# One layer of a hybrid decoder on Trainium2: prompt attention with scores as five one-pass products of split operands

## The chip, the cores and the metric

The kernel runs on one core of a Trainium2 chip. Its metric is device time in microseconds (us) for one launch, the median of several runs. The engines named below are PE (TensorE, with PEld for its weight loads), DVE (VectorE), ACT (ScalarE), POOL (GpSimd) and SP (SyncE, which issues transfers here). Each engine runs its own list of instructions in order; semaphores order the engines against each other.

## The reference

One inference step of a one-layer decoder trunk, in float32, for a prompt of 512 tokens and a group of 8 sequences with 8 new tokens each. A combined input projection feeds a state-space branch and a latent attention branch; the two are gated and merged, and a mixture of 32 experts follows. Only the attention of the prompt tokens is touched here: 8 heads, a key of 128 components per head plus 64 rotated components that all heads share.

```python
q = (rms_norm(q_a, p['mla_q_norm_g']) @ p['w_q_b']).reshape(b, t, MLA_HEADS, QK_NOPE + ROPE_DIM)
q_rope = rope(q[..., QK_NOPE:], pos)
...
s = (jnp.einsum('bqhr,bkr->bhqk', q_lat, c)
     + jnp.einsum('bqhp,bkp->bhqk', q_rope, kr)).astype(jnp.float32) * ATTN_SCALE
s = jnp.where(k_pos[None, :] <= q_pos[:, None], s, -jnp.inf)
pr = jax.nn.softmax(s, axis=-1).astype(c.dtype)
return jnp.einsum('bhqk,bkr->bqhr', pr, c)
```

## The kernel before

The kernel is written by hand as a row of stages: latents, prompt attention, sample attention, merge b, convolution, state-space scan, merge a, choice of experts, experts. Each stage is one block with a list of instructions per engine, and ends in a barrier of all engines. Nothing of the sample attention can start before the prompt attention has ended, apart from three units of cache rows that POOL fetches ahead at the start of the prompt attention. The change lies in `stage_prompt_attention` alone.

That stage first rotates the queries (into `q_rot`), transposes the key weights (`wkT`) and computes the values of all heads (`val`). Then it goes through 32 turns: turn i stands for head h = i // 4 and query block q = i % 4 of 128 queries. Block q sees the first n = 128(q+1) keys, so n is 128, 256, 384 and 512 in the four turns of a head. The work is pipelined over turns by the order in which it is written. In turn i each engine does, in this order:

- PE: the scores of turn i into a PSUM bank (L442, the 128 key components, and L443, the 64 rotated ones), the transposes of the probabilities of turn i-1 (L450, q+1 of them), the product with the values of turn i-2 (L459), and one of four parts of the preparation of the next head (L405 queries, L409 keys, L412 latent queries of the sample tokens, L417 transposes of the rotated queries).
- ACT: the copy of the transposed probabilities of turn i-1 out of PSUM (L496), the exponential of turn i (L504), and the copy of the part of the next head (L472, L473, L475, L477, L479, L480).
- DVE: reciprocal (L535) and scaling (L537) of the probabilities of turn i-1; then, once the scores of turn i have landed, the causal mask (L542), the row maximum (L544) and its negative (L546); then the copy of the output of turn i-2 (L551).

The last head (h = 7) has no preparation of a next one. DVE's two main pieces, in its own order:

```python
if 1 <= i <= n_steps:
    dve.wait_ge(expd, j + 1)
    dve.reciprocal(...); dve.tensor_scalar(prob[:, j % 2, 0:n], ...).then_inc(normed, 1)
if i < n_steps:
    dve.wait_ge(scored, i + 1)
    dve.tensor_tensor(diag, ...); dve.reduce_max(mx, ...); dve.tensor_scalar(neg, ...).then_inc(maxed, 1)
```

PE waits for `normed` of turn i-1 ahead of the transposes L450, for `expd` of turn i-2 ahead of the scores, and for `prep_out` (ACT's copies) ahead of each part and of a head's first scores. ACT waits for `pt_ready` (the transposes) ahead of L496 and for `maxed` ahead of L504.

Of the kernel before, what the change touches and what calls it, by code (L numbers as in the profile page):

```python
# [8 lines left out]
F32 = mybir.dt.float32  # L9
F32R = mybir.dt.float32r  # L10
I32 = mybir.dt.int32
U32 = mybir.dt.uint32
ALU = mybir.AluOpType
ACT = mybir.ActivationFunctionType
AX = mybir.AxisListType.X

P = 128
D = 1024
SEQ = 512
NSEQ, TS = 8, 8  # L20
NS = NSEQ * TS
T = SEQ + NS
# [6 lines left out]
HEADS, NOPE, ROPE, VH = 8, 128, 64, 128  # L29
# [15 lines left out]
ATT_SCALE = (NOPE + ROPE) ** -0.5  # L45
# [4 lines left out]
H2 = T // 2  # L50
# [14 lines left out]
K_CAUS = K_ONE + P  # L65
# [267 lines left out]
def stage_prompt_attention(nc, io, sb):  # L333

    with ExitStack() as ctx:
        sem = ctx.enter_context(signals(nc, "prompt_attention"))
# [2 lines left out]
        wkT = buf("wkT", [P, HEADS, KVL])  # L339
        q_rot = buf("q_rot", [P, NT, HEADS, ROPE])  # L340
        rt = [buf(f"qrt{i}", [P, HEADS, ROPE // 2]) for i in range(4)]
        qn_h = buf("qn_h", [P, 2, T])
        kn_h = buf("kn_h", [P, 2, SEQ])
        val = buf("val", [P, 4, HEADS, VH])
        qr_h = buf("qr_h", [ROPE, 2, SEQ])
        prob = buf("prob", [P, 2, SEQ])
        probT = buf("probT", [P, 2, 4, P])
        mx = buf("mx", [P, 2])
# [3 lines left out]
        K = sb.const  # L352
        ahead_in, q_put = sem("ahead_in"), sem("q_put")
        wk_ready, wk_out, rot_ready, rot_out, rot_vec = sem("wk_ready"), sem("wk_out"), sem("rot_ready"), sem("rot_out"), sem("rot_vec")
        prep_ready, prep_out = sem("prep_ready"), sem("prep_out")
        scored, maxed, vec, expd, normed = sem("scored"), sem("maxed"), sem("vec2"), sem("expd"), sem("normed")
        pt_ready, pt_out, pv_ready, pv_out, val_ready, val_out = (sem(n) for n in ("pt_ready", "pt_out", "pv_ready", "pv_out", "val_ready", "val_out"))
        w_val = sb.wkv[:].rearrange("p r (h d) -> p r h d", h=HEADS)[:, :, :, NOPE:NOPE + VH]
# [4 lines left out]
        with nc.Block() as block:  # L363
# [17 lines left out]
            def _(pe):  # L381
# [15 lines left out]
                def prep(h, part):  # L397

                    m = 4 * h + part
                    if m >= 1:  # L400
                        pe.wait_ge(prep_out, m)
                    if part == 0:
                        for piece in range(2):
                            for k in range(2):
                                mm = pe.matmul(banks[:, piece, 0:H2], wq[:, k, h * QH:h * QH + NOPE],  # L405
                                               sb.qnT[:, k, piece * H2:(piece + 1) * H2], start=(k == 0), stop=(k == 1))
                    elif part == 1:
                        for r in range(2):
                            mm = pe.matmul(banks[:, 0, :], sb.wkv[:, r, h * 256:h * 256 + NOPE], sb.cT[:, r, 0:SEQ], start=(r == 0), stop=(r == 1))  # L409
                    elif part == 2:  # L410
                        for r in range(2):
                            mm = pe.matmul(banks[:, 1, r * NS:(r + 1) * NS], wkT[:, h, r * P:(r + 1) * P], qn_h[:, h % 2, SEQ:T], start=True, stop=True)  # L412
                    else:
                        for i in range(NT):
                            n = ROWS[i]
                            o = banks[0:ROPE, 0, P * i:P * i + n] if i < 4 else banks[0:ROPE, 1, 0:n]
                            mm = pe.transpose(o, q_rot[0:n, i, h, :], K[0:n, K_ID:K_ID + n])  # L417
                    mm.then_inc(prep_ready, 1)

                for u in range(8):  # L420
# [13 lines left out]
                for i in range(n_steps + 2):  # L434
                    if i < n_steps:
                        h, q = step(i)
                        pe.wait_ge(prep_out, 4 * h + 4)
                        if i >= 2:
                            pe.wait_ge(expd, i - 1)
                        n = (q + 1) * P  # L440
                        o = banks[:, 2 + i % 2, 0:n]
                        pe.matmul(o, qn_h[:, h % 2, q * P:(q + 1) * P], kn_h[:, h % 2, 0:n], start=True, stop=False)  # L442
                        pe.matmul(o, qr_h[:, h % 2, q * P:(q + 1) * P], sb.krT[:, 0:n], start=False, stop=True).then_inc(scored, 1)  # L443
                    if 1 <= i <= n_steps:
                        j = i - 1
                        pe.wait_ge(normed, j + 1)
                        if j >= 2:
                            pe.wait_ge(pt_out, j - 1)
                        for k in range(step(j)[1] + 1):
                            mm = pe.transpose(banks[:, 4 + 3 * (j % 2), k * P:(k + 1) * P], prob[:, j % 2, k * P:(k + 1) * P], K[:, K_ID:K_ID + P])  # L450
                        mm.then_inc(pt_ready, 1)
                    if 2 <= i:
                        j = i - 2
                        h, q = step(j)
                        pe.wait_ge(pt_out, j + 1)
                        if j >= 2:
                            pe.wait_ge(pv_out, j - 1)
                        for k in range(q + 1):
                            mm = pe.matmul(banks[:, 5 + j % 2, 0:P], val[:, k, h, :], probT[:, j % 2, k, :], start=(k == 0), stop=(k == q))  # L459
                        mm.then_inc(pv_ready, 1)  # L460
                    if i < n_steps and step(i)[0] + 1 < HEADS:
                        prep(step(i)[0] + 1, step(i)[1])

            @block.scalar
            def _(act):
                def prep_copy(h, part):
                    m = 4 * h + part
                    act.wait_ge(prep_ready, m + 1)
                    if part == 0:
                        if h >= 2:  # L470
                            act.wait_ge(scored, 4 * h - 4)
                        act.activation(qn_h[:, h % 2, 0:H2], banks[:, 0, 0:H2], ACT.Copy)  # L472
                        ins = act.activation(qn_h[:, h % 2, H2:T], banks[:, 1, 0:H2], ACT.Copy)  # L473
                    elif part == 1:
                        ins = act.activation(kn_h[:, h % 2, :], banks[:, 0, :], ACT.Copy)  # L475
                    elif part == 2:
                        ins = act.activation(sb.qlS[:, :, :, h, :], banks[:, 1, 0:2 * NS].rearrange("p (r b t) -> p r b t", r=2, b=NSEQ), ACT.Copy)  # L477
                    else:
                        act.activation(qr_h[:, h % 2, :], banks[0:ROPE, 0, :], ACT.Copy)  # L479
                        ins = act.activation(sb.qrS[0:ROPE, :, h, :], banks[0:ROPE, 1, 0:NS].rearrange("p (b t) -> p b t", b=NSEQ), ACT.Copy)  # L480
                    ins.then_inc(prep_out, 1)

                for u in range(8):
                    i, half = divmod(u, 2)
                    act.wait_ge(val_ready, u + 1)
                    act.activation(val[:, i, 4 * half:4 * half + 4, :], banks[:, 2 + u % 4, :].rearrange("p (h v) -> p h v", h=4), ACT.Copy).then_inc(val_out, 1)
# [23 lines left out]
            def _(dve):  # L510
# [16 lines left out]
                for u in range(4):  # L527
                    dve.wait_ge(wk_ready, u + 1)
                    dve.tensor_copy(wkT[:, 2 * u:2 * u + 2, :], banks[:, 2 + u, :].rearrange("p (h r) -> p h r", h=2)).then_inc(wk_out, 1)
                for i in range(n_steps + 2):  # L530
                    if 1 <= i <= n_steps:
                        j = i - 1
                        n = (step(j)[1] + 1) * P
                        dve.wait_ge(expd, j + 1)
                        dve.reciprocal(den[:, j % 2:j % 2 + 1], den[:, j % 2:j % 2 + 1]).then_inc(vec, 1)  # L535
                        dve.wait_ge(vec, 3 * j + 3)
                        dve.tensor_scalar(prob[:, j % 2, 0:n], prob[:, j % 2, 0:n], den[:, j % 2:j % 2 + 1], None, ALU.mult).then_inc(normed, 1)  # L537
                    if i < n_steps:
                        q = step(i)[1]
                        dve.wait_ge(scored, i + 1)  # L540
                        diag = banks[:, 2 + i % 2, q * P:(q + 1) * P]
                        dve.tensor_tensor(diag, diag, K[:, K_CAUS:K_CAUS + P], ALU.add).then_inc(vec, 1)  # L542
                        dve.wait_ge(vec, 3 * i + 1)
                        dve.reduce_max(mx[:, i % 2:i % 2 + 1], banks[:, 2 + i % 2, 0:(q + 1) * P], AX).then_inc(vec, 1)  # L544
                        dve.wait_ge(vec, 3 * i + 2)
                        dve.tensor_scalar(neg[:, i % 2:i % 2 + 1], mx[:, i % 2:i % 2 + 1], -ATT_SCALE, None, ALU.mult).then_inc(maxed, 1)  # L546
                    if 2 <= i:
                        j = i - 2
                        h, q = step(j)
                        dve.wait_ge(pv_ready, j + 1)  # L550
                        dve.tensor_copy(sb.oT[:, h, q * P:(q + 1) * P], banks[:, 5 + j % 2, 0:P]).then_inc(pv_out, 1)  # L551


def stage_sample_attention(nc, io, sb):
# [2081 lines left out]
```

## Time and profile before

| what | value |
|---|---|
| median of 3 runs | 2597.01 us (2594.32 to 2598.78) |
| profiled execution, its time | 2604.68 us |
| profiled execution, its span | 2602.9 us |
| PE busy over the whole span | 92% |
| mean granted clock of PE | 0.946 |
| the 32 turns of the prompt attention | from 129.9 us of the span to about 252 us |
| one head of them in the steady state | 15.17 us |

A row of a grouped view gives the line, the engine, the operation, the names of the output and inputs, the shape and the count; behind the bar stand the busy time in us and the mean of one in ns, and then the idle time just before these instructions with what ended it. A row of the timeline gives the start in us, the length in us, engine and line; the bracket has the idle time before it. A float32 matmul shows as two PE instructions, so "x2" on L442 is one product. Durations of matmuls overlap their neighbours', so the distance between starts is what a matmul takes from PE.

### The profile page before, as it was taken

The page shows a single profiled execution, that of the slowest core. Times are in us where ns is not written, and L with a number is a line of the kernel's source. Part 1 is how long each engine was busy: PE and PEld are TensorE (multiplying, and loading weights), DVE is VectorE, ACT ScalarE, POOL GpSimd, SP SyncE. Part 2 cuts the span into 40 slices and gives each one's busy share as a digit, 9 for nine tenths or more (in the row PEclk, how much of TensorE's full clock was granted, in tenths as well). Part 3 has the DMA queues.
Part 4 walks back from the last instruction along what each step waited for, and adds up shares of the span by engine and source line. Part 5 has one row for each costly group of instructions (what it writes and reads, how often), then busy time and mean ns, then how long its engine had stood idle before and what let it go on. Part 6 is the DMA issues. An engine that isn't in the chain of part 4 may idle for free. (4 is left out here: it accounts for less than half of the span.)

```text
span 2602.9 us, 38413 instructions
## 1 busy us (share of the span) xinstructions
PE 2404.9 (92%) x14463; PEld 1889.6 (73%) x14463; DVE 1838.8 (71%) x2099; ACT 1325.8 (51%) x1410; POOL 463.4 (18%) x372
## 2 busy tenths in 40 slices
PE   8798999989969999979898999999999999999993
PEld 5355677989944544479777788888888888888883
DVE  0345776247756665634456899999999999999997
ACT  0243224223234543432233777777777777777774
POOL 0000330000022322200013422222112221122221
PEclk9899998989978988989997999999999999999997
DMA  4101782322142343042354999999999999999995
GB/s 152 72 1 43 287 295 82 81 71 82 49 146 61 95 132 93 6 114 82 142 174 134 364 402 395 389 380 381 386 377 384 371 379 383 388 384 376 377 374 179
DMA packets 248575, 589.80 MB, mean 227 GB/s; under 512 B 28880, under 2 KB 120272, under 8 KB 243984
## 3 DMA queue, kind: packets, MB, share of 16 engines
q1 hardware_dynamic: 231432, 512.62, 53.8%
q0 software_dynamic: 17024, 75.53, 9.5%
q8 instruction: 83, 1.36, 0.2%
q14 instruction: 36, 0.29, 0.0%
HBM read 551.77 MB, written 36.32 MB: 226 GB/s over the span
## 5 line engine op out<-in xcount | busy, mean ns | idle before, releaser
L2418 DVE TENSOR_TENSOR w_lo<-w_raw,w_hi 128x2048 fp32r<-128x2048 f32 x291 | 660.2, 2289 | 56.1 <-ACT w_hi L2368 54.5
L2368 ACT ACTIVATE w_hi<-w_raw 128x2048 fp32r<-128x2048 f32 x288 | 550.2, 1916 | 130.4 <-PE banks L2311 118.7
L2311 PE MATMUL banks<-w_hi,x_hi 128*128 128x512 f32 x1024 | 319.9, 394 | 2.1 <-DVEq L2457 2.1
L2311 PE MATMUL banks<-w_lo,x_hi 128*128 128x512 f32 x1024 | 316.9, 391 | 0.0
L2311 PE MATMUL banks<-w_hi,x_lo 128*128 128x512 f32 x1024 | 316.3, 390 | 0.0
L2418 DVE TENSOR_TENSOR w_lo<-mergedT,w_hi 128x2048 fp32r<-128x2048 f32 x96 | 220.0, 2292 | 40.0 <-ACT w_hi L2368 39.8
L2311 PEld LDWEIGHTS banks<-w_hi,x_lo 128*128 128x128 f32 x1024 | 192.8, 188 | 41.0
L2311 PEld LDWEIGHTS banks<-w_lo,x_hi 128*128 128x128 f32 x1024 | 192.8, 188 | 40.9
L2311 PEld LDWEIGHTS banks<-w_hi,x_hi 128*128 128x128 f32 x1024 | 190.5, 189 | 40.0 <-DVEq L2457 2.1
L2271 POOL DMA_INDIRECT y_sum<-xT,to_row x32 | 50.9, 1590 | 845.6 <-ACT xT L2400 845.6
L2368 ACT ACTIVATE w_hi<-mergedT 128x2048 fp32r<-128x2048 f32 x96 | 183.8, 1915 | 34.0 <-PE banks L2311 30.5
L2311 PE MATMUL banks<-w_hi,h_hi 128*128 128x512 f32 x512 | 158.5, 391 | 0.0
L2311 PE MATMUL banks<-w_hi,h_lo 128*128 128x512 f32 x512 | 158.0, 390 | 0.0
L2311 PE MATMUL banks<-w_lo,h_hi 128*128 128x512 f32 x512 | 157.7, 389 | 0.0
L1452 PE MATMUL banks<-wz,xT 128*128 128x512 f32 (+1 forms) x320 | 147.8, 616 | 0.9 <-ACT zs L1567 0.9
L1452 PEld LDWEIGHTS banks<-wz,xT 128*128 128x128 f32 (+1 forms) x320 | 58.6, 188 | 76.3 <-issue 75.9
L2311 PEld LDWEIGHTS banks<-w_lo,h_hi 128*128 128x128 f32 x512 | 96.1, 188 | 20.8
L2311 PEld LDWEIGHTS banks<-w_hi,h_hi 128*128 128x128 f32 x512 | 96.0, 188 | 20.8 <-DVE w_lo L2418 0.3
L2311 PEld LDWEIGHTS banks<-w_hi,h_lo 128*128 128x128 f32 x512 | 96.1, 188 | 20.0
L1390 POOL TENSOR_TENSOR xdt<-xs_t,dt 128x512 f32<-128x512 f32 (+1 forms) x20 | 26.1, 1304 | 427.2 <-ACT xs_t L1557 427.2
L1034 PE MATMUL banks_a<-part_hi_a,w_mhi_a 128*128 128x288 f32 x384 | 83.2, 298 | 14.5 <-DVE w_mlo_a L1070 14.5
L1070 DVE TENSOR_TENSOR w_mlo_a<-w_raw_a,w_mhi_a 128x1024 fp32r<-128x1024 f32 x24 | 29.4, 1225 | 85.0 <-ACT w_mhi_a L1044 85.0
(470 smaller groups left out, 4627.7 us busy)
## 6 DMA issues: line engine op xcount, KB each, us to landing
w_raw<-in_exp_w_gu SPq DMA_DIRECT2D x196, 1024.0 KB, 9.4
w_raw<-in_exp_w_down SPq DMA_DIRECT2D x96, 1024.0 KB, 7.0
mergedT<-in_exp_w_gu SPq DMA_DIRECT2D x64, 1024.0 KB, 9.1
mergedT<-in_exp_w_down SPq DMA_DIRECT2D x32, 1024.0 KB, 10.0
w_x<-in_w_in SPq DMA_DIRECT2D x11, 1024.0 KB, 5.3
out<-h SPq DMA_DIRECT2D x20, 512.0 KB, 2.6
wz<-in_w_in SPq DMA_DIRECT2D x4, 2048.0 KB, 11.2
dec<-acs_rows SPq DMA_DIRECT2D x16, 512.0 KB, 4.0
```

Of the source, the lines that this page charges most:

```text
L1034: mm = pe.matmul(bank_of(u)[:, piece], wp[:, u % NW, k, :], part[:, piece * H2:(piece + 1) * H2], start=(k == 0 and wp is w_hi and n == 0) ...
L1070: dve.tensor_tensor(w_lo[:, u % NW], w_raw[:, u % NR], w_hi[:, u % NW].bitcast(F32), ALU.subtract).then_inc(w_low, 1)
L1390: ins = pool.tensor_tensor(heads(o[0:n, k % 2], n), x, f[:, g * HG:(g + 1) * HG].unsqueeze(2).broadcast_to((n, HG, PD)), ALU.mult)
L1452: mm = pe.matmul(banks[0:n, 7, :], sb.xT[:, q, P * i:P * i + n], wz[:, g % 2, q, :], start=(q == 0), stop=(q == KD - 1))
L2271: pool.indirect_dma_start(out=io.y_sum, out_offset=bass.IndirectOffsetOnAxis(ap=to_row[:, par, :].bitcast(U32), axis=0), in_=y_out, in_off ...
L2311: mm = pe.matmul(banks[:, bank + c, :], x[:, k, :], part[:, s % NHI, j, c * 512:(c + 1) * 512], start=start, stop=last)
L2368: act.activation(w_hi[:, s % NHI], raw(s, par), ACT.Copy).then_inc(hi_ready, 1)
L2418: dve.tensor_tensor(w_lo[:, s % NHI], raw(s, par), w_hi[:, s % NHI].bitcast(F32), ALU.subtract).then_inc(lo_ready, 1)
```

## The change

The queries and keys of the prompt are split into a high part in the one-pass type float32r (`q_hi`, `k_hi`, a copy by ACT) and the rest (`q_lo`, `k_lo`, a subtraction by DVE). The scores are then five one-pass products in place of two float32 ones. The rotated queries' high and low parts stand on top of each other on 128 partitions (`qr_two`), against the rotated keys' high part on both halves and their low part on both halves (`kr_hi`, `kr_lo`, made once). DVE gets these subtractions as `prep_rest`: the rest of part 0 at the end of its turn q = 1, that of part 1 in turn 2, that of part 2 in turn 3 (the code takes `step(i - 1)`), and PE waits for each ahead of the next part. In DVE's turn, mask, maximum and negative of turn i are moved ahead of reciprocal and scaling of turn i-1. The parts 2 and 3 of the preparation change places, a head's first scores wait for `prep_low` (DVE) in place of `prep_out`, and `val` moves onto `mergedT`, a buffer that is free at this time.

```diff
         elif part == 2: / else:      (PE: the q_rot transposes are now part 2, the latent queries part 3)
...
                     m = 4 * h + part
                     if m >= 1:
                         pe.wait_ge(prep_out, m)
+                        pe.wait_ge(prep_low, 3 * h + part)
...
-                        pe.wait_ge(prep_out, 4 * h + 4)
+                        pe.wait_ge(prep_low, 3 * h + 3)
+                        pe.wait_ge(kr_low, 2)
                         if i >= 2:
                             pe.wait_ge(expd, i - 1)
                         n = (q + 1) * P
-                        pe.matmul(o, qn_h[:, h % 2, q * P:(q + 1) * P], kn_h[:, h % 2, 0:n], start=True, stop=False)
-                        pe.matmul(o, qr_h[:, h % 2, q * P:(q + 1) * P], sb.krT[:, 0:n], start=False, stop=True).then_inc(scored, 1)
+                        pe.matmul(o, q_hi[:, h % 2, at], k_hi[:, h % 2, 0:n], start=True, stop=False)
+                        pe.matmul(o, q_hi[:, h % 2, at], k_lo[:, h % 2, 0:n], start=False, stop=False)
+                        pe.matmul(o, q_lo[:, h % 2, at], k_hi[:, h % 2, 0:n], start=False, stop=False)
+                        pe.matmul(o, qr_two[:, h % 2, at], kr_hi[:, 0:n], start=False, stop=False)
+                        pe.matmul(o, qr_two[:, h % 2, at], kr_lo[:, 0:n], start=False, stop=True).then_inc(scored, 1)
...
-                        act.activation(qn_h[:, h % 2, 0:H2], banks[:, 0, 0:H2], ACT.Copy)
-                        ins = act.activation(qn_h[:, h % 2, H2:T], banks[:, 1, 0:H2], ACT.Copy)
+                        act.activation(q_hi[:, h % 2, 0:H2], banks[:, 0, 0:H2], ACT.Copy)
+                        act.activation(q_hi[:, h % 2, H2:SEQ], banks[:, 1, 0:SEQ - H2], ACT.Copy)
+                        ins = act.activation(q_new[:, h % 2, :], banks[:, 1, SEQ - H2:H2], ACT.Copy)
...
+                for a in range(2):
+                    act.activation(kr_hi[a * ROPE:(a + 1) * ROPE], sb.krT[:, 0:SEQ], ACT.Copy).then_inc(kr_high, 1)
...
+                def prep_rest(h, part):
+                    dve.wait_ge(prep_out, 4 * h + part + 1)
+                    if part == 0:
+                        dve.tensor_tensor(q_lo[:, h % 2, 0:H2], banks[:, 0, 0:H2], q_hi[:, h % 2, 0:H2].bitcast(F32), ALU.subtract)
+                        ins = dve.tensor_tensor(q_lo[:, h % 2, H2:SEQ], banks[:, 1, 0:SEQ - H2], q_hi[:, h % 2, H2:SEQ].bitcast(F32), ALU.subtract)
+                    elif part == 1:
+                        ins = dve.tensor_tensor(k_lo[:, h % 2, :], banks[:, 0, :], k_hi[:, h % 2, :].bitcast(F32), ALU.subtract)
+                    else:
+                        ins = dve.tensor_tensor(qr_two[ROPE:2 * ROPE, h % 2, :], banks[0:ROPE, 0, :], qr_two[0:ROPE, h % 2, :].bitcast(F32), ALU.subtract)
+                    ins.then_inc(prep_low, 1)
+
+                dve.wait_ge(kr_high, 2)
+                for a in range(2):
+                    dve.tensor_tensor(kr_lo[a * ROPE:(a + 1) * ROPE], sb.krT[:, 0:SEQ], kr_hi[0:ROPE].bitcast(F32), ALU.subtract).then_inc(kr_low, 1)
+                for part in range(3):
+                    prep_rest(0, part)
                 for i in range(n_steps + 2):
+                    if i < n_steps:
+                        q = step(i)[1]
+                        dve.wait_ge(scored, i + 1)
+                        (mask, maximum and negative of turn i, as before; the negative also waits for expd)
                     if 1 <= i <= n_steps:
                         (reciprocal and scaling of turn i-1, as before)
-                    if i < n_steps:
-                        (mask, maximum and negative of turn i)
                     if 2 <= i:
                         (output copy of turn i-2, as before)
+                    if 1 <= i <= n_steps:
+                        h, q = step(i - 1)
+                        if h + 1 < HEADS and q < 3:
+                            prep_rest(h + 1, q)
```

## Rows read from the trace of the kernel before

**Rows 1.** Busy time by stretch, one steady head: us, engines (instructions), PE clock, DMA.

```profile
190.29:205.46 15.17, 14.01 (x67) 8.79 (x67) 6.96 (x25) 6.18 (x18) 0.00 (x0) 1.00 0.00 1
```

**Rows 2.** Timeline of PE over the turns of that steady head.

```profile
187.52 0.55 PE L450 MATMUL banks<-const,prob 128*128 128x128 f32 x3
...
188.35 0.77 PE L417 MATMUL banks<-const,q_rot 128*64 128x128 f32 x5
...
190.29 0.49 PE L442 MATMUL banks<-kn_h,qn_h 128*128 128x128 f32 x2 [1.17 <-ACT qrS L480]
...
191.13 0.66 PE L450 MATMUL banks<-const,prob 128*128 128x128 f32 x4
...
194.23 0.59 PE L442 MATMUL banks<-kn_h,qn_h 128*128 128x256 f32 x2
...
195.39 0.33 PE L450 MATMUL banks<-const,prob 128*128 128x128 f32 x1
...
196.44 1.88 PE L409 MATMUL banks<-cT,wkv 128*128 128x512 f32 x4
...
198.16 0.81 PE L442 MATMUL banks<-kn_h,qn_h 128*128 128x384 f32 x2
...
199.74 0.44 PE L450 MATMUL banks<-const,prob 128*128 128x128 f32 x2
...
200.24 0.56 PE L412 MATMUL banks<-qn_h,wkT 128*128 128x64 f32 x4
...
200.63 1.08 PE L442 MATMUL banks<-kn_h,qn_h 128*128 128x512 f32 x2
```

**Rows 3.** Timeline of DVE in the same stretch.

```profile
188.69 0.15 DVE L546 TENSOR_SCALAR neg<-mx 128x1 f32<-128x1 f32 x1
188.76 0.28 DVE L551 COPY oT<-banks 128x128 f32<-128x128 f32 x1
...
189.69 0.16 DVE L535 RECIPROCAL den<-den 128x1 f32<-128x1 f32 x1 [0.65 <-ACT prob L504]
189.88 0.49 DVE L537 TENSOR_SCALAR prob<-prob,den 128x512 f32<-128x512 f32 x1
...
196.65 0.29 DVE L551 COPY oT<-banks 128x128 f32<-128x128 f32 x1 [0.21 <-PE banks L459]
```

**Rows 4.** Groups of instructions by line and shape, DVE, over the 32 turns.

```profile
L542 DVE TENSOR_TENSOR banks<-banks,const 128x128 f32<-128x128 f32 x32 | 9.6, 300 | 62.7 <-PE banks L443 62.7
...
L544 DVE TENSOR_REDUCE mx<-banks 128x1 f32<-128x512 f32 x8 | 5.5, 691 | 0.3
...
L544 DVE TENSOR_REDUCE mx<-banks 128x1 f32<-128x128 f32 x8 | 2.3, 291 | 0.3
L537 DVE TENSOR_SCALAR prob<-prob,den 128x128 f32<-128x128 f32 x8 | 2.3, 287 | 0.3
```

**Rows 5.** Chain that ended last, a stretch of one-pass products in the experts stage.

```profile
1479.60 17.72 PE banks L2311 x78
```

**Rows 6.** Groups by line and shape: a subtraction from PSUM into float32r.

```profile
L2422 DVE TENSOR_TENSOR h_lo<-banks,h_hi 128x512 fp32r<-128x512 f32 x64 | 44.0, 687 | 0.1
```

**Rows 7.** Timeline: the queries' part (L405) in turn 0 of two heads.

```profile
130.71 3.90 PE L405 MATMUL banks<-qnT,wq 128*128 128x288 f32 x8
...
192.29 2.11 PE L405 MATMUL banks<-qnT,wq 128*128 128x288 f32 x8
```

**Rows 8.** Busy time by stretch before and after two falls of the granted clock.

```profile
128.00:130.00 2.00, 0.89 (x6) 0.59 (x7) 0.00 (x0) 1.09 (x4) 0.00 (x0) 1.00 0.00 0
130.00:132.00 2.00, 2.00 (x7) 1.48 (x8) 0.74 (x3) 1.40 (x3) 0.00 (x0) 0.73 0.00 0
...
246.00:248.00 2.00, 1.00 (x5) 1.00 (x6) 0.65 (x2) 0.23 (x2) 0.00 (x0) 0.74 0.00 0
```

**Rows 9.** Timeline at the last turn: DVE's scaling and the transposes behind it.

```profile
246.46 0.49 DVE L537 TENSOR_SCALAR prob<-prob,den 128x512 f32<-128x512 f32 x1
...
247.00 1.11 PE L450 MATMUL banks<-const,prob 128*128 128x128 f32 x4 [1.82 <-DVE prob L537]
```

More of the change, by code:

```diff
@@ L341, in stage_prompt_attention @@
         rt = [buf(f"qrt{i}", [P, HEADS, ROPE // 2]) for i in range(4)]
[L342 to L345, printed above, removed]
+        split = lambda n, s: ctx.enter_context(nc.sbuf_tensor(n, s, F32R))
+        q_hi, q_lo, k_hi, k_lo = (split(n, [P, 2, SEQ]) for n in ("q_hi", "q_lo", "k_hi", "k_lo"))
+        q_new = buf("q_new", [P, 2, NS])
+        val = sb.mergedT[:].rearrange("p k t -> p (k t)")[:, 0:4 * HEADS * VH].rearrange("p (i h v) -> p i h v", i=4, h=HEADS)
+        qr_two = split("qr_two", [2 * ROPE, 2, SEQ])
+        kr_hi, kr_lo = split("kr_hi", [2 * ROPE, SEQ]), split("kr_lo", [2 * ROPE, SEQ])
         prob = buf("prob", [P, 2, SEQ])
@@ L354, in stage_prompt_attention @@
         wk_ready, wk_out, rot_ready, rot_out, rot_vec = sem("wk_ready"), sem("wk_out"), sem("rot_ready"), sem("rot_out"), sem("rot_vec")
-        prep_ready, prep_out = sem("prep_ready"), sem("prep_out")
+        prep_ready, prep_out, prep_low = sem("prep_ready"), sem("prep_out"), sem("prep_low")
+        kr_high, kr_low = sem("kr_high"), sem("kr_low")
         scored, maxed, vec, expd, normed = sem("scored"), sem("maxed"), sem("vec2"), sem("expd"), sem("normed")
@@ L410, in prep @@
                     elif part == 2:
-                        for r in range(2):
-                            mm = pe.matmul(banks[:, 1, r * NS:(r + 1) * NS], wkT[:, h, r * P:(r + 1) * P], qn_h[:, h % 2, SEQ:T], start=True, stop=True)
-                    else:
                         for i in range(NT):
@@ L417, in prep @@
                             mm = pe.transpose(o, q_rot[0:n, i, h, :], K[0:n, K_ID:K_ID + n])
+                    else:
+                        for r in range(2):
+                            mm = pe.matmul(banks[:, 1, r * NS:(r + 1) * NS], wkT[:, h, r * P:(r + 1) * P], q_new[:, h % 2, :], start=True, stop=True)
                     mm.then_inc(prep_ready, 1)
@@ L440, in _ @@
                         n = (q + 1) * P
-                        o = banks[:, 2 + i % 2, 0:n]
-                        pe.matmul(o, qn_h[:, h % 2, q * P:(q + 1) * P], kn_h[:, h % 2, 0:n], start=True, stop=False)
-                        pe.matmul(o, qr_h[:, h % 2, q * P:(q + 1) * P], sb.krT[:, 0:n], start=False, stop=True).then_inc(scored, 1)
+                        o, at = banks[:, 2 + i % 2, 0:n], slice(q * P, (q + 1) * P)
+                        pe.matmul(o, q_hi[:, h % 2, at], k_hi[:, h % 2, 0:n], start=True, stop=False)
[3 more added lines that the diff above has]
+                        pe.matmul(o, qr_two[:, h % 2, at], kr_lo[:, 0:n], start=False, stop=True).then_inc(scored, 1)
                     if 1 <= i <= n_steps:
@@ L471, in prep_copy @@
                             act.wait_ge(scored, 4 * h - 4)
-                        act.activation(qn_h[:, h % 2, 0:H2], banks[:, 0, 0:H2], ACT.Copy)
-                        ins = act.activation(qn_h[:, h % 2, H2:T], banks[:, 1, 0:H2], ACT.Copy)
+                        act.activation(q_hi[:, h % 2, 0:H2], banks[:, 0, 0:H2], ACT.Copy)
+                        act.activation(q_hi[:, h % 2, H2:SEQ], banks[:, 1, 0:SEQ - H2], ACT.Copy)
+                        ins = act.activation(q_new[:, h % 2, :], banks[:, 1, SEQ - H2:H2], ACT.Copy)
                     elif part == 1:
-                        ins = act.activation(kn_h[:, h % 2, :], banks[:, 0, :], ACT.Copy)
+                        ins = act.activation(k_hi[:, h % 2, :], banks[:, 0, :], ACT.Copy)
                     elif part == 2:
+                        act.activation(qr_two[0:ROPE, h % 2, :], banks[0:ROPE, 0, :], ACT.Copy)
+                        ins = act.activation(sb.qrS[0:ROPE, :, h, :], banks[0:ROPE, 1, 0:NS].rearrange("p (b t) -> p b t", b=NSEQ), ACT.Copy)
+                    else:
                         ins = act.activation(sb.qlS[:, :, :, h, :], banks[:, 1, 0:2 * NS].rearrange("p (r b t) -> p r b t", r=2, b=NSEQ), ACT.Copy)
-                    else:
-                        act.activation(qr_h[:, h % 2, :], banks[0:ROPE, 0, :], ACT.Copy)
-                        ins = act.activation(sb.qrS[0:ROPE, :, h, :], banks[0:ROPE, 1, 0:NS].rearrange("p (b t) -> p b t", b=NSEQ), ACT.Copy)
                     ins.then_inc(prep_out, 1)
+                for a in range(2):
+                    act.activation(kr_hi[a * ROPE:(a + 1) * ROPE], sb.krT[:, 0:SEQ], ACT.Copy).then_inc(kr_high, 1)
                 for u in range(8):
@@ L529, in _ @@
                     dve.tensor_copy(wkT[:, 2 * u:2 * u + 2, :], banks[:, 2 + u, :].rearrange("p (h r) -> p h r", h=2)).then_inc(wk_out, 1)
-                for i in range(n_steps + 2):
+                def prep_rest(h, part):
[5 more added lines that the diff above has]
+                        ins = dve.tensor_tensor(k_lo[:, h % 2, :], banks[:, 0, :], k_hi[:, h % 2, :].bitcast(F32), ALU.subtract)
+                    else:
+                        ins = dve.tensor_tensor(qr_two[ROPE:2 * ROPE, h % 2, :], banks[0:ROPE, 0, :], qr_two[0:ROPE, h % 2, :].bitcast(F32), ALU.subtract)
[5 more added lines that the diff above has]
+                    prep_rest(0, part)
+                for i in range(n_steps + 2):
+                    if i < n_steps:
+                        q = step(i)[1]
+                        dve.wait_ge(scored, i + 1)
+                        diag = banks[:, 2 + i % 2, q * P:(q + 1) * P]
+                        dve.tensor_tensor(diag, diag, K[:, K_CAUS:K_CAUS + P], ALU.add).then_inc(vec, 1)
+                        dve.wait_ge(vec, 2 * i + max(i - 1, 0) + 1)
+                        dve.reduce_max(mx[:, i % 2:i % 2 + 1], banks[:, 2 + i % 2, 0:(q + 1) * P], AX).then_inc(vec, 1)
+                        dve.wait_ge(vec, 2 * i + max(i - 1, 0) + 2)
+                        if i >= 2:
+                            dve.wait_ge(expd, i - 1)
+                        dve.tensor_scalar(neg[:, i % 2:i % 2 + 1], mx[:, i % 2:i % 2 + 1], -ATT_SCALE, None, ALU.mult).then_inc(maxed, 1)
                     if 1 <= i <= n_steps:
@@ L535, in _ @@
                         dve.reciprocal(den[:, j % 2:j % 2 + 1], den[:, j % 2:j % 2 + 1]).then_inc(vec, 1)
-                        dve.wait_ge(vec, 3 * j + 3)
+                        dve.wait_ge(vec, min(2 * j + 4, 2 * n_steps) + j + 1)
                         dve.tensor_scalar(prob[:, j % 2, 0:n], prob[:, j % 2, 0:n], den[:, j % 2:j % 2 + 1], None, ALU.mult).then_inc(normed, 1)
-                    if i < n_steps:
[L539 to L546, printed above, removed]
                     if 2 <= i:
```

## The prediction

> **What bounds the kernel now.** I read the stretch before anything else, because the change touches one stage that ends in a barrier: what the stage gains or loses goes to the end in full, unless a transfer was waiting behind it. I first took the busy time by stretch for one steady head [rows 1]. The reader sees that PE is busy for 14.01 of 15.17 us at full clock (1.00, the 2.4 GHz level), while DVE and ACT are busy for less than half. So the turns are bound by PE, and the missing 1.2 us are one gap: in the timeline of PE [rows 2] the scores of turn 0 start at 190.29 after 1.17 us in which PE waited for ACT's copy L480. No transfer is near. Then I took PE's timeline and set marks in it: T(q), the start of the transposes in turn q. They stand at 187.52, 191.13, 195.39 and 199.74, and since a head repeats after 15.17 the next T(3) is at 202.69. From mark to mark that is 3.6 (3 to 0), 4.3 (0 to 1), 4.4 (1 to 2) and 2.95 (2 to 3). Last I looked at what DVE does and waits for: its mask waits 62.7 us in total for the scores [rows 4], so DVE is early in every turn and has scaled turn i-1 before the scores of turn i land. That is what lets PE go from scores to transposes without a gap: in [rows 2] T(3) at 187.52 to T(0) has no idle but that before L442.
>
> **The products.** The old scores take, from their start to T: 0.84 at n = 128 (190.29 to 191.13), 1.16 at 256 (194.23 to 195.39), 1.58 at 384 (198.16 to 199.74) and 2.06 at 512 (200.63 to 202.69), 5.64 in a head [rows 2]. For one-pass products the chain shows 78 of 512 columns in 17.72 us, 0.227 each [rows 5]. At 128 columns there is no such row. The lower bound is a quarter of 0.227, 0.057; the upper is 0.13 or so if the load of 128 weight columns sets the pace. The nearest row is the latent queries' part, four instructions with 128 weight columns that stream only 64: 200.24 to 200.63, 0.10 each [rows 2]. I take 0.11 at 128, 0.12 at 256, 0.18 at 384 and 0.227 at 512. Five of them are 0.54, 0.60, 0.88 and 1.14, together 3.16. PE's own work falls by 2.5 us in a head; the bounds of the short ones move this by 0.3.
>
> The Trainium skill ("TensorE: Matmul & The Clock Gate", section "LDWEIGHTS (loading the stationary operand)") says that a weight load takes its columns over 1.2 GHz, so 0.107 us for 128 columns however few columns are streamed; that speaks against one-pass products of short blocks, and by streaming alone the sum would be 0.3 us lower in a head. The 0.10 in the row agrees with it.
>
> **The order on DVE.** This is the part that decides. PE's list is scores(i), then transposes(i-1), which wait for the scaling of i-1. That scaling now stands behind mask, maximum and negative of turn i, which wait for scores(i). So PE idles in every turn from the end of the scores until DVE has gone through five instructions. From mask to T: mask 0.34 with its step [rows 4], maximum 0.29 at 128 and 0.69 at 512 [rows 4], so 0.42 and 0.56 between, each with 0.04 to the next; negative 0.07 to the next start (188.69 to 188.76), reciprocal 0.19 (189.69 to 189.88) [rows 3]; scaling of the turn before, 0.29 at 128 [rows 4] and 0.49 at 512 [rows 3], so 0.35 and 0.42 between; and 0.05 to PE (246.46 + 0.49 to 247.00) [rows 9]. In turns 0 to 3 that is 1.48, 1.41, 1.60 and 1.81, together 6.3. Ahead of it lies the landing of the scores: four starts, the length of the last (0.24 to 0.40) and 0.04, so 0.71, 0.81, 1.09 and 1.35 from their start to the mask.
>
> **The rests.** DVE makes the low parts in turns 1, 2 and 3, behind the copy of oT, and PE's next part waits for each (`prep_low`), with the next scores queued behind. A rest of 512 columns is 0.69 [rows 6]; that of the queries is two pieces, 0.8. The oT copy starts 1.26 after T(1) (196.65 against 195.39) [rows 2, 3] and takes 0.29; in turns 2 and 3 it follows PE's product with the values at once, 0.2 after the part's old start. The ends of the rests are then 2.35, 1.70 and 2.01 after T in turns 1, 2, 3, where PE was ready at 1.05 (196.44), 0.50 (200.24) and 0.83 (188.35).
>
> One head, from mark to mark (start of the part, its length, landing of the scores, mask to T):
> - T(0) to T(1): 1.16 (192.29, [rows 7]) + 1.94 + 0.81 + 1.41 = 5.3
> - T(1) to T(2): 2.40 + 1.72 + 1.09 + 1.60 = 6.8
> - T(2) to T(3): 1.75 + 0.55 (five transposes of 0.11) + 1.35 + 1.81 = 5.5
> - T(3) to T(0): 2.05 + 0.39 + 0.71 + 1.48 = 4.6
>
> That makes 22.2 in place of 15.17, although PE has 2.5 less to do and the gap ahead of L442 is gone (the next scores hang on a rest made earlier): +7.05, in the seven heads that prepare another, 49.3. In the last head nothing is prepared; the same sums without parts and rests (1.16, 1.05, 0.50 for the start) give 3.4, 3.7, 3.7 and 2.6 (13.4) against 15.17 less its parts and gap (10.4): +3. Before the first turn the rests of head 0 lie in series with PE's parts: 0.8 + 0.69 + 0.69, less the latent queries' part and copy that moves out of the way, +1.4. ACT does two short copies more; it is busy for 6.18 of 15.17 [rows 1], so these cost nothing, and if its cover were gone they would be 0.3 us in a head. The rotated keys' split lies under 20 us in which DVE has nothing to do. `val` in another buffer and the two parts that change places cost nothing in themselves. Sum: +53.7, so 2650.7 for the median (the profiled execution, 2604.68, would come to 2658).
>
> **The clock.** In the new turns PE works 12.2 of 22.2 us, and between the scores of turn 2 and T(0) about 4 of 12, in pieces with gaps of 1.2 to 2.0 us. The trace shows two falls to the lower level in or next to this stage. In 128 to 130 PE was busy 0.89 of 2 us, and in the next 2 us the clock is 0.73 of full; at the last turn, a gap of 1.82 us [rows 9] stands at the fall in 246 to 248, 0.74 [rows 8]. Both came after less idle than a new head holds. What it costs shows in the queries' part: 3.90 at the low clock, 2.11 at the full one [rows 7], +1.8; the transposes and value products ahead of it double likewise (1.16, +1), and scores and parts of turns 2 and 3 add up to 2 more. If it falls once in a head and comes back in the long work of turn 0, the bounds are 1.8 and 4.8; I take 3.5, for seven heads 24.5, and 2 for the last. Forecast: 2597.0 + 53.7 + 26.5 = 2677.
>
> [...]
>
> **Rivals.**
> 1. The clock holds. For it: a gap of 1.17 in every head before, and clock 1.00 in all steady heads [rows 1, 2]. Against it: two falls at less idle. 2651.
> 2. The clock stays low through whole heads: most of PE's work on the path (about 9 of 12 us) doubles, +9 to 10 in each of seven heads in place of 3.5. 2597 + 54 + 68 = 2719, at the most. Against it: 3.7 us of unbroken work in turn 0 brought it back within about 3.4 us at 134.
> 3. Faster: the wait for the scaling is covered. Then a head gains the 2.5 of the products and the 1.2 of the gap, 3.7 in each of eight, 29.6 less 1.4: 2569. It decides if mask to T fits into work that PE still has between scores(i) and transposes(i-1). The list of PE has none there, so only a DVE far faster than in [rows 3, 4] would do.
> 4. The change does nothing that can be measured: the stalls of 6.3 in a head shrink to the 3.7 gained, with the rests hidden. That needs both terms wrong by half.
>
> **How the numbers follow.** Forecast (clock falls once a head) 0.62, its own range 2662 to 2700; rival 1 0.24, rival 2 0.07, rival 3 0.04, rival 4 0.03. The range reaches to rival 1, with 11 below it for the bounds of products (2 to 3), steps between engines (a tenth per turn, 3) and rests, and above to 2705: 2640 to 2705. A difference under 0.2% (5 us) is about what a measurement can't tell from none. Faster 0.04, same 0.03, slower 0.93.
>
> **What would show it.** In the changed profile the transposes must show idle time released by DVE's scaling, about 1.5 us in each of 32 turns; the scaling must start behind the negative of the next turn; parts L405, L409 and the rotated transposes must wait for the low-part subtractions in two or three turns of a head; a head must take 22 us at clock 1.00, or some 26 with a clock near 0.8; five products of 512 columns must take 1.14. The forecast is wrong if PE finds work in these gaps, if the rests end ahead of PE's part, or if the granted clock stays at 1.00.

## The result and the profile after

The changed kernel takes 2690.18 us (median of 4 runs, 2683.7 to 2690.46) against 2597.9 us before (4 runs, 2594.32 to 2604.14). The ratio is 1.0347, with a 95% interval of 1.0321 to 1.0372: slower by 3.5%. The profiled execution took 2690.06 us, with a span of 2688.3.

Where the time went shows in PE's timeline. Here is one head of the changed kernel from T(0) to T(0), with its start us, length, line and, in the bracket, the idle time before it and what ended it. T(q), the start of the transposes in turn q, is now L458.

```profile
186.29 1.11 PE L458 MATMUL banks<-const,prob 128*128 128x128 f32 x4 [1.50 <-DVE prob L575]
...
188.48 3.12 PE L409 MATMUL banks<-qnT,wq 128*128 128x288 f32 x8
...
191.22 0.50 PE L447 MATMUL banks<-k_hi,q_hi 128*128 128x256 f32 x1
...
193.62 0.33 PE L458 MATMUL banks<-const,prob 128*128 128x128 f32 x1 [1.43 <-DVE prob L575]
...
195.99 1.96 PE L413 MATMUL banks<-cT,wkv 128*128 128x512 f32 x4 [1.14 <-DVE q_lo L545]
...
200.46 0.44 PE L458 MATMUL banks<-const,prob 128*128 128x128 f32 x2 [1.63 <-DVE prob L575]
...
202.19 0.77 PE L418 MATMUL banks<-const,q_rot 128*64 128x128 f32 x5 [1.07 <-DVE k_lo L547]
...
206.16 0.55 PE L458 MATMUL banks<-const,prob 128*128 128x128 f32 x3 [1.83 <-DVE prob L575]
...
208.35 1.09 PE L421 MATMUL banks<-q_new,wkT 128*128 128x64 f32 x4 [1.19 <-DVE qr_two L549]
...
212.00 1.11 PE L458 MATMUL banks<-const,prob 128*128 128x128 f32 x4 [1.50 <-DVE prob L575]
```

Two kinds of wait are new. The transposes, which stood without a gap in [rows 2], wait 1.4 to 1.8 us for DVE's scaling in every turn, and the parts L413, L418 and L421 wait 1.1 to 1.2 us for the subtraction of the rest. The gap of 1.17 ahead of a head's first scores [rows 2] is gone: L447 carries no idle time. The same stretch on DVE shows why the scaling is late. These are mask, maximum, negative, reciprocal and scaling of one turn:

```profile
192.23 0.30 DVE L562 TENSOR_TENSOR banks<-banks,const 128x128 f32<-128x128 f32 x1 [3.21 <-PE banks L451]
192.56 0.42 DVE L564 TENSOR_REDUCE mx<-banks 128x1 f32<-128x256 f32 x1
193.02 0.15 DVE L568 TENSOR_SCALAR neg<-mx 128x1 f32<-128x1 f32 x1
193.09 0.15 DVE L573 RECIPROCAL den<-den 128x1 f32<-128x1 f32 x1
193.28 0.29 DVE L575 TENSOR_SCALAR prob<-prob,den 128x128 f32<-128x128 f32 x1
```

DVE is idle for 3.21 us until the scores land, and only then works off the maximum of this turn and, behind it, the scaling of the last one, whose exponential had long been done. The list of waits over the 32 turns has the sums (us in total, times, longest):

```profile
DVE banks L562 <- PE banks L451: 90.9, 32, 4.7
...
PE banks L458 <- DVE prob L575: 51.2, 32, 1.8
...
PE banks L421 <- DVE qr_two L549: 9.9, 8, 1.6
...
PE banks L418 <- DVE k_lo L547: 7.5, 7, 1.1
PE banks L413 <- DVE q_lo L545: 7.2, 7, 1.1
```

PE waits 51.2 us for the scaling and 24.6 us for the three rests. The busy time by stretch (length, PE, PEld, DVE, ACT, POOL, then PE's granted clock) is to be read beside [rows 1]:

```profile
160.00:190.00 30.00, 20.20 (x75) 14.87 (x75) 9.00 (x29) 6.13 (x19) 0.00 (x0) 0.67 0.00 0
190.00:220.00 30.00, 18.89 (x82) 14.24 (x80) 9.88 (x33) 6.90 (x22) 0.00 (x0) 0.82 0.00 1
```

The clock, 1.00 in the steady heads before, is 0.67 and 0.82 here. In windows of 1 us it is at one of its two levels nearly throughout: between 157.57 and 321.16 it falls six times, once in each head, and the first five falls last about 17 and about 10 us by turns. One of the long falls begins in 173 to 174, behind the transposes of turn 2 (T(2) is at 172.42), and ends in 190 to 191, in the queries' part of the next turn 0:

```profile
173.00:174.00 1.00, 0.08 (x1) 0.00 (x0) 0.88 (x2) 0.84 (x3) 0.00 (x0) 0.72 0.00 0
...
190.00:191.00 1.00, 1.00 (x5) 0.75 (x4) 0.00 (x0) 0.00 (x0) 0.00 (x0) 0.74 0.00 0
```

The short ones begin one turn later, behind T(3) (207 to 208, with T(3) at 206.16). So PE's busy time of about two thirds overstates its work: part of it is the same work at the lower level of 1.2 GHz, as the queries' part (3.12 here, 2.11 in [rows 7]) and the four transposes (1.11 here, 0.66 in [rows 2]) show.

From T(0) to T(0), the heads of the changed kernel take 28.7, 25.7, 28.8, 25.7, 28.9 and 25.8 us, 27.3 in the mean, against 15.17. The sample attention starts at 342.5 us of the span in place of 251.95, 90.5 later. About 5 of these us are gone again at the first product of the experts, in the stage that chooses them (1487.0 against 1401.8, 85.2 later); the profiled execution of before was itself 7 above its median, and the medians are 92 apart. I did not follow these 5 us further.

### The profile page after: what moved, and what is told of

Its sections match the earlier page's. It is cut to its first block and busy times, and to the rows that moved or that the text cites. A ratio compares the mean times of both kernels' runs of the same rounds, so it can differ in the third digit from the quotient of the medians.

```text
span 2688.3 us, 38583 instructions
## 1 busy us (share of the span) xinstructions
PE 2418.2 (90%) x14495; PEld 1913.8 (71%) x14495; DVE 1855.3 (69%) x2133; ACT 1325.9 (49%) x1420; POOL 463.6 (17%) x372
## 5 line engine op out<-in xcount | busy, mean ns | idle before, releaser
L1103 DVE TENSOR_TENSOR w_mlo_a<-w_raw_a,w_mhi_a 128x1024 fp32r<-128x1024 f32 x24 | 29.4, 1225 | 85.2 <-ACT w_mhi_a L1077 85.2
## 6 DMA issues: line engine op xcount, KB each, us to landing
wz<-in_w_in SPq DMA_DIRECT2D x4, 2048.0 KB, 10.5
```

The costliest lines, as they stand in the source:

```text
L1103: dve.tensor_tensor(w_lo[:, u % NW], w_raw[:, u % NR], w_hi[:, u % NW].bitcast(F32), ALU.subtract).then_inc(w_low, 1)
```

## The experiments

In all tables and texts "before" is the kernel before, run on the same chip on the same occasion; a ratio stands with its 95% interval. The first four kernels and the last four ran on different chips, so kernels from the two groups are compared by their ratios.

| kernel | median us | before | ratio |
|---|---|---|---|
| order_back | 2615.93 | 2598.56 | 1.007 [1.0047, 1.0094] |
| order_only | 2693.99 | 2598.56 | 1.0365 [1.0348, 1.0382] |
| fill4 | 2664.89 | 2598.56 | 1.0244 [1.0225, 1.0263] |
| rests_out | 2659.52 | 2598.56 | 1.0231 [1.0210, 1.0251] |
| fill6 | 2662.26 | 2601.4 | 1.0234 [1.0203, 1.0266] |
| products_alone | 2585.93 | 2601.4 | 0.9939 [0.9923, 0.9955] |
| rest_early | 2604.92 | 2601.4 | 1.0012 [0.9996, 1.0028] |
| spread | 2590.25 | 2601.4 | 0.9961 [0.9946, 0.9977] |

**order_back: the change with DVE's old order.**

```diff
 for i in range(n_steps + 2):
+    if 1 <= i <= n_steps:
+        (reciprocal and scaling of turn i-1)
     if i < n_steps:
         (mask, maximum and negative of turn i)
-    if 1 <= i <= n_steps:
-        (reciprocal and scaling of turn i-1)
     (copy of oT, then the rest, as in the change)
```

> The changed kernel with DVE's old order: reciprocal and scaling of turn i-1 ahead of mask, maximum and negative of turn i; the five products and the rests stay. My theory (the order is the main cost): the 51 us in which PE waits for the scaling go, the parts still wait for the rests (which now stand behind the negative), a head falls from 25.7 to about 15.9 us, and the clock stays up: 2600, between 2592 and 2612. Rival (the rests and their waits are the main cost, the order is a detail): it stays above 2670.

Measured 2615.93: of the 92 us, 74 are gone by this edit alone, so the order is the main cost and the rival falls. The time is 4 above my range. PE's timeline shows what is left, with no wait at L458 in the steady heads:

```profile
154.73 0.27 PE L458 MATMUL banks<-const,prob 128*128 128x128 f32 x1
154.84 1.05 PE L467 MATMUL banks<-probT,mergedT 128*128 128x128 f32 x8
157.03 1.96 PE L413 MATMUL banks<-cT,wkv 128*128 128x512 f32 x4 [1.14 <-DVE q_lo L545]
...
161.93 0.77 PE L418 MATMUL banks<-const,q_rot 128*64 128x128 f32 x5 [1.62 <-DVE k_lo L547]
...
166.37 0.63 PE L421 MATMUL banks<-q_new,wkT 128*128 128x64 f32 x4 [1.54 <-DVE qr_two L549]
```

The three waits for the rests are 4.3 us in a head. A head at the full clock takes 16.33 (151.07 to 167.40), near the 15.9 of the expectation. Two of the six heads are like this; the other four take 17.3 to 17.6, since with these gaps too the clock falls (0.94 in 160 to 220). I had counted on a clock that holds.

**order_only: the kernel before with the new order on DVE, and nothing else.**

```diff
 (kernel before)
+    (mask, maximum and negative of turn i, waits renumbered)
     (reciprocal and scaling of turn i-1)
-    (mask, maximum and negative of turn i)
```

> The kernel before with the new order on DVE alone, two float32 products, no rests. My theory: PE waits for the scaling in all 32 turns; old landing plus mask to transposes is 12.4 us in a head where the scores alone took 5.6, so +6.5 us in each of 8 heads, and the clock falls in the gaps, +10 to +26: 2660 to 2675. Rival (the order costs nothing by itself, since the products and rests make the new waits): within 5 us of before.

Measured 2693.99, as slow as the whole change without any of its products or rests: the rival is out. That the two totals agree so closely is chance, since this kernel has the dearer scores and no rests. The time is 19 above my upper figure. PE's timeline in one of its heads:

```profile
193.80 0.44 PE L450 MATMUL banks<-const,prob 128*128 128x128 f32 x2 [1.63 <-DVE prob L548]
194.07 0.39 PE L459 MATMUL banks<-probT,val 128*128 128x128 f32 x2
194.29 0.88 PE L412 MATMUL banks<-qn_h,wkT 128*128 128x64 f32 x4
194.97 2.02 PE L442 MATMUL banks<-kn_h,qn_h 128*128 128x512 f32 x2
196.91 2.07 PE L443 MATMUL banks<-krT,qr_h 64*128 64x512 f32 x2
200.82 0.90 PE L450 MATMUL banks<-const,prob 128*128 128x128 f32 x3 [1.83 <-DVE prob L548]
```

The waits are those of the change, 1.63 and 1.83. But the clock falls within L412, and the float32 scores of turn 3 then run at the low level: 2.02 where [rows 2] has 1.08. The old scores of turn 3 take 2.06 us at the full clock and the new ones 1.14 by the prediction, so a low clock costs the old ones more (an estimate from these figures), and six heads take 27.1 us in the mean (153.84 to 316.17).

**fill4 and fill6: idle products in the gap.** They are of no use and have no place in a kernel; they only keep PE at work.

```diff
                     if 1 <= i <= n_steps:
                         j = i - 1
+                        if j >= 2:
+                            pe.wait_ge(pt_out, j - 1)
+                        for _ in range(4):          # 6 in fill6
+                            pe.matmul(banks[:, 4 + 3 * (j % 2), 0:P], K[:, K_ID:K_ID + P], K[:, K_ID:K_ID + P], start=True, stop=True)
                         pe.wait_ge(normed, j + 1)
```

> The changed kernel with four float32 products of 128 columns of no use on PE in every turn, between the scores and the wait for the scaling, into the bank that the transposes overwrite. They take 0.85 us at the full clock and fit into the gap. Theory (the clock's fall is a third of the loss): the granted clock stays near 1.00 in the stage and the kernel gets 20 to 30 us faster though PE does more: 2660 to 2670. Rival (the gaps alone cost, the clock is a reading without price): the same or up to 15 us slower than the changed kernel, 2690 to 2705.

> As fill4 with six idle products in a turn, 1.28 us at the full clock where the gap is 1.43 to 1.83. Theory: with the clock held a head takes the 22.2 us of the prediction's sum and the kernel 2651 to 2657, some 8 to 12 us faster than with four. Rival (four had already given back all that the clock cost, the rest is the waits): 2663 or more, since PE only has more to do.

With four, PE has more to do, the waits for the rests stay, and the kernel is 25 us faster than the change (2664.89, inside the range): the fall of the clock has a price of its own. Six came to 2662.26, not to 2651 to 2657, and by the ratios that is no clear difference from four. The trace says why. One head kept the full clock throughout, the next did not:

```profile
178.21 0.66 PE L464 MATMUL banks<-const,prob 128*128 128x128 f32 x4
...
183.50 0.33 PE L464 MATMUL banks<-const,prob 128*128 128x128 f32 x1
...
190.32 0.44 PE L464 MATMUL banks<-const,prob 128*128 128x128 f32 x2 [0.30 <-DVE prob L581]
...
196.03 0.55 PE L464 MATMUL banks<-const,prob 128*128 128x128 f32 x3 [0.49 <-DVE prob L581]
...
199.30 2.87 PE L457 MATMUL banks<-const 128*128 128x128 f32 x12
201.96 0.91 PE L464 MATMUL banks<-const,prob 128*128 128x128 f32 x4
```

From T(0) at 178.21 the marks are 5.29, 6.82 and 5.71 apart. The clock falls behind the waits for the rests, which the idle products don't fill, and the twelve instructions (six products) of turn 0, 1.50 elsewhere, take 2.87 and push T(0) to 201.96. The four heads behind it take 24.0 to 24.1, with one such fall in each. In the head before this one, T(0) to T(0) is 22.71 (155.50 to 178.21): that is what a head of the change costs at the full clock. The idle products did not lengthen it: in fill4, with two thirds of them, the four distances between marks at the full clock are 5.30, 6.83, 5.70 and 4.87, again 22.7. So neither theory of fill6 is right as written: the sum for the held clock is confirmed, but six products don't hold it.

**rests_out: the rests left out.** The subtractions of heads 2 to 7 are not made, and nothing waits for them.

```diff
-                        if h + 1 < HEADS and q < 3:
+                        if h + 1 < 2 and q < 3:
                             prep_rest(h + 1, q)
-    pe.wait_ge(prep_low, 3 * h + part)
+    pe.wait_ge(prep_low, min(3 * h + part, 6))       # and the same ahead of the scores
```

> The changed kernel with the low parts left out for heads 2 to 7 (the products read the low parts of heads 0 and 1 again): no subtraction and no wait for one in these heads. Theory: PE's parts in turns 1, 2 and 3 start 1.35, 1.25 and 1.2 us earlier in six heads, 3.8 in a head, -23 us, and some more from the clock: 2655 to 2667. Rival (DVE's rests are hidden behind the wait for the scaling anyway): within 5 us of the changed kernel.

Measured 2659.52, 31 below the change, inside the range. PE still waits for the scaling exactly as long, 51.2 us in 32 turns as in the change:

```profile
PE banks L458 <- DVE prob L575: 51.2, 32, 1.8
```

Its waits for the rests fell from 24.6 us to 4.3. The rests add their waits to those of the order; they do not hide behind them.

**products_alone: DVE's old order and the rests left out** (both edits above). The products read the low parts of heads 0 and 1 in all later heads.

> DVE's old order, and the low parts left out for heads 2 to 7 (the products read those of heads 0 and 1 again): what the five products bring when neither the order nor the rests stand in the way. The prediction's price for that is 3.7 us in a head, 2569, if PE were the bound throughout. I expect less: from the landing of turn 3's scores through negative, exponential and scaling to T(0) are 4.2 us, PE has 2.9 us of work there, so 1.3 of the 3.7 come back as a wait: 2579, between 2573 and 2587. Rival (PE's saved passes are worth nothing, since weight loads or DVE set the pace): 2595 or more.

Measured 2585.93, inside the range, ratio 0.9939: this is what the five one-pass products are worth, with the gap ahead of a head's first scores gone, about 15 us. A head takes 12.72 (186.44 to 199.16), 2.45 less than before. It is not 3.7 less mainly because T(0) now waits for the chain behind the scores of turn 3:

```profile
186.44 0.66 PE L458 MATMUL banks<-const,prob 128*128 128x128 f32 x4 [0.76 <-DVE prob L564]
...
199.16 0.66 PE L458 MATMUL banks<-const,prob 128*128 128x128 f32 x4 [0.78 <-DVE prob L564]
```

That is 0.8 of the missing 1.25 us. T(3) waits for the same chain: the last score product of turn 3 starts 0.50 before it in place of 0.23, and DVE's scaling ends 0.06 before it. That makes about 1.0; I did not find the rest.

**rest_early: order_back with the rests ahead of the copy of oT.**

```diff
     (negative of turn i)
+    if 1 <= i <= n_steps: prep_rest(h + 1, q), as in the change
     (copy of oT of turn i-2)
-    if 1 <= i <= n_steps: prep_rest(h + 1, q)
```

> order_back with the rests ahead of the copy of oT on DVE. PE's next part waits for a rest, nobody near waits for oT: 0.3 us less in each of three turns of seven heads, -6 us against order_back: 2610. Rival (the wait for PE's values product sets the time of the rest in no turn): the same as order_back.

Measured 2604.92; by the ratios (1.0012 against 1.007) it gains about 15 us on order_back, not 6. At the full clock a head falls from 16.33 to 15.57 (147.63 to 163.20), which in seven heads is 5 of them, near the expectation. The granted clock says where the others come from: it is 1.00 from 160 to 250 us of the span, where order_back has 0.91 to 0.94. The waits of L413 and L418 fell together from 21.3 to 16.3 us (2.1 less for the first, 2.9 for the second), that of L421 stayed at 11.0 in the sum, though at the full clock it is shorter too (1.34 for 1.54), and between 160 and 250 the clock no longer fell.

**spread: the rests where DVE has time.**

```diff
     (reciprocal and scaling of turn i-1)
+    if 1 <= i <= n_steps and q of turn i-1 < 2: prep_rest(h + 1, q)
     (mask, maximum and negative of turn i)
+    if 1 <= i <= n_steps and q of turn i-1 == 2: prep_rest(h + 1, q)
     (copy of oT of turn i-2)
...
-    pe.wait_ge(prep_low, 3 * h + part)
+    pe.wait_ge(prep_low, 3 * h + min(part, 2))
...
-    pe.wait_ge(prep_low, 3 * h + 3)
+    pe.wait_ge(prep_low, 3 * h + 2)
     (three products of q_hi, q_lo, k_hi, k_lo)
+    pe.wait_ge(prep_low, 3 * h + 3)
     (two products of qr_two)
```

> DVE's old order, with the rests of parts 0 and 1 in the time in which DVE waits for the scores (ahead of the mask), that of part 2 behind the negative and ahead of oT; the latent queries' part no longer waits for a rest, and only the last two products of a turn wait for the rotated queries' rest. Theory (the rests cost only by their place): a head of about 14.2 to 15 us, 2590 to 2602, level with the kernel before. Rival (the rests ahead of the mask delay the exponential, and with it the next transposes, as much as they give): like order_back, 2612 or more.

Measured 2590.25, ratio 0.9961 with an interval below 1: faster than both kernels, though by only 0.4% against the one before, with every term of the computation in place. One head, 13.55 us (183.78 to 197.33) where I expected 14.2 to 15, has these waits:

```profile
183.78 0.66 PE L459 MATMUL banks<-const,prob 128*128 128x128 f32 x4 [0.47 <-DVE prob L565]
...
188.80 1.96 PE L413 MATMUL banks<-cT,wkv 128*128 128x512 f32 x4 [0.15 <-DVE q_lo L546]
...
192.26 0.77 PE L418 MATMUL banks<-const,q_rot 128*64 128x128 f32 x5 [0.18 <-DVE k_lo L548]
...
196.41 0.33 PE L451 MATMUL banks<-kr_hi,qr_two 128*128 128x128 f32 x1 [0.17 <-DVE qr_two L550]
...
197.33 0.66 PE L459 MATMUL banks<-const,prob 128*128 128x128 f32 x4 [0.48 <-DVE prob L565]
```

The waits for the rests fall from 3.4 us in a head of the change to 0.5, and the clock stays at 1.00:

```profile
160.00:190.00 30.00, 27.62 (x159) 21.21 (x158) 19.14 (x62) 13.75 (x44) 0.00 (x0) 1.00 0.00 1
```

The sample attention starts at 238.8, 13 us earlier than before. DVE is now busy for 19.1 of 30 us.

## Why the prediction was right

The forecast was 2677 with a range of 2640 to 2705; measured were 2690. The mechanism is the one named: the order makes PE wait, the rests add to it, and the clock falls about once in a head. The clock's term is too small.

- **The order on DVE.** Mask to T was worked out as 1.48, 1.41, 1.60 and 1.81; in the profile after, from 192.23 to 193.62 it is 1.39 in turn 1. The wait at the transposes is 51.2 us in 32 turns, 1.6 each, where I wrote about 1.5. order_back takes it away and 74 us with it; order_only puts it into the kernel before and reproduces the loss.
- **The rests.** PE's parts were to wait in turns 1, 2 and 3, by 1.35, 1.25 and 1.2 us; they wait 1.14, 1.07 and 1.19. rests_out gives 31 us back: 20 of the waits (24.6 to 4.3), and the clock is higher (0.83 in 160 to 190, where the change has 0.67).
- **One head from mark to mark.** Predicted for the held clock were 5.3, 6.8, 5.5 and 4.6. fill6 shows 5.29, 6.82 and 5.71 at the full clock, fill4 4.87 for the last, and the undisturbed head is 22.7 in place of 22.2, so 7.5 more than before in place of 7.05.
- **The products.** Five in place of two were to save 2.5 us of PE's time in a head, and the gap another 1.2. products_alone has 2.45 of these 3.7, as its own expectation said, mostly because a chain over DVE and ACT comes to light. The price at 128 columns was taken at 0.11 from start to start; order_back has 0.11 to 0.12 between the last four such products, so not the streamed columns but the load of the weights sets the pace there, as the rows in the last section show.
- **The clock** is the term that was mis-sized. I took 3.5 us in each of seven heads and 2 in the last, 26.5. The heads of the change are 27.3 in the mean, which is 4.6 above the 22.7 without a fall. The picture was right: one fall in a head, and the first five of the six end in the long work of turn 0. A fall lies across T(0), so its price is read from the three distances that it touches. The long one from 173 makes T(2) to T(0) to T(1) 7.27, 6.60 and 7.33 where the full clock has 5.7, 4.87 and 5.3: 5.3 us, above my bounds of 1.8 to 4.8. The short one from 207 makes the last two 5.84 and 8.12: 3.8 us. My 3.5 was the price of a short one; three of the six are long. The last head takes 16.5 from T(0) to its last transposes in place of 10.4, 6.1 more where I had 5.
- **The sum.** Up to T(0) of turn 4, 12.0 us were lost (157.57 against 145.6, by [rows 2] three heads of 15.17 before 191.13); six heads lose 72.6, the last 6.1, together 90.7. Predicted were 80.2. Of the difference of 10.5 in these six heads and the last, the clock has 6.6 in the six, the waits 2.8, and the last head 1.1. Up to T(0) of turn 4 the forecast had 12.0 too (7.05, 1.4 and 3.5), but there its agreement is partly luck: the clock falls four times in that stretch (behind 132, 139, 146 and 153), where one fall was counted.
- **The rivals.** A held clock (2651) does not occur in the change; that it would have been near 2651 follows from the 22.7 of fill4 and fill6, but no kernel here held it throughout. The clock stayed low through no whole head (2719). The faster rival needed the wait to be covered; order_only rules it out. Without the order its direction is right and its size is not: it had 28 us for the products, and products_alone gains 15.

The Trainium skill ("TensorE: Matmul & The Clock Gate", section "HAM oscillation — how this bites in real kernels") describes bursts of matmuls with DMA waits of about 3 to 5 us between them, after each of which the next burst starts cold. The gaps here are shorter, 1.07 to 1.83 us in a head, so that case is not this one, and the trace agrees only in part: the clock falls once in every head (0.67 to 0.83 of full over 30 us), but most of the gaps pass without a fall.

## What to carry to other kernels

When a pipelined engine serves two turns at once, look at what the bound engine waits for next, and do that first; work for a later consumer belongs behind it, even if its input is ready at the same time. A result that is already possible must not stand in a list behind a wait for something that the bound engine is still making. New side work costs by its place: PE waited 3.4 us in a head for three subtractions at the end of the turn, and 0.5 once they stood where their engine was waiting anyway and PE asked for them later.

## What the runs showed of the hardware

Short gaps had a second price of more than half the first. Of the 12.1 us that a head lost, 7.5 are the longer way at the full clock (22.7 against 15.17) and 4.6 the lower clock (27.3 against 22.7). The gaps are seven in a head, 1.07 to 1.83 us each and 9.8 together. Filling gaps with idle products made the kernel 25 us faster (2690.18 to 2664.89; ratios 1.0347 and 1.0244). Between order_back and rest_early the three gaps in a head at the full clock became shorter by 0.2 to 0.4 us (L413 1.14 to 0.79, L418 1.62 to 1.42, L421 1.54 to 1.34), and the clock stayed at 1.00 where order_back had 0.91 to 0.94. How much idle time the clock bears cannot be told from these runs.

With short streams the load of the weights sets the pace of PE. Four rows of the kernel before, in the stage of the latents at clock 1.00, show it (16 instructions each; the first shape is contraction by weight columns, the last number the streamed columns):

```profile
29.26 1.89 PE L243 MATMUL banks<-w_lat,xT 128*128 128x64 f32 x16
31.00 1.92 PE L245 MATMUL banks<-w_dt,xT 128*128 128x32 f32 x16
...
71.08 1.09 PE L243 MATMUL banks<-w_lat,xT 128*64 128x64 f32 x16
72.02 1.07 PE L245 MATMUL banks<-w_dt,xT 128*64 128x32 f32 x16
```

With 128 weight columns an instruction takes 0.109 us whether it streams 64 or 32 columns (29.26 to 31.00, and 31.00 to 32.75, where the next group starts); with 64 weight columns and 64 streamed it takes 0.059 (71.08 to 72.02). The one-pass products of 128 columns, at 0.11 with 128 weight columns, fit this.

At the lower clock such a product goes from 0.11 to 0.21 us from start to start (184.17 to 184.38 in the changed kernel, inside the long fall): the loads slow down with the clock.

```profile
184.17 0.41 PE L450 MATMUL banks<-kr_hi,qr_two 128*128 128x128 f32 x1
...
184.38 0.41 PE L451 MATMUL banks<-kr_lo,qr_two 128*128 128x128 f32 x1
```
